# Router scores taken from the rows before the layer norm, the choice marked in place, token parts in natural column order

**Trace summary.** How to read it: one execution, slowest core, us unless ns; L and a number is a source line. 1 busy time by engine, 2 the same in 40 slices (tenths; PEclk the granted TensorE clock), 3 DMA queues, 4 the chain that set the end, 5 groups by cost and what they waited for, 6 DMA issues and landing times.

```text
span 1379.3 us, 20721 instructions
## 1 busy us (share of the span) xinstructions
PE 1309.4 (95%) x8104; PEld 975.9 (71%) x8104; DVE 776.9 (56%) x1462; ACT 563.9 (41%) x1012; POOL 109.4 (8%) x130
## 2 busy tenths in 40 slices
PE   7989999999899999999989999999999988999997
PEld 7867444444686764344339988899998876999985
DVE  3976312112578651112145799877775676577766
ACT  4563211211446431111124335276654473466552
POOL 1030000000001200000002362000000011000000
PEclk9999999999999989999998999999999999999999
DMA  9338899999744579999997437685756520656630
GB/s 304 134 149 331 352 421 421 421 421 421 244 151 183 217 289 423 421 421 421 421 384 233 147 102 116 153 272 183 243 213 209 182 70 1 214 183 198 245 136 31
DMA packets 130072, 347.64 MB, mean 252 GB/s; under 512 B 10277, under 2 KB 86331, under 8 KB 105412
## 3 DMA queue, kind: packets, MB, share of 16 engines
q1 hardware_dynamic: 125232, 332.29, 63.9%
q0 software_dynamic: 3888, 13.55, 4.3%
q10 hardware_dynamic: 868, 0.63, 0.1%
HBM read 342.25 MB, written 4.19 MB: 251 GB/s over the span
## 4 chain that ended last, share of the span: by engine, by line
PE 70%; DVE 14%; DMA 7%; SPq 4%; ACT 2%; issue 2%; POOL 0%; DVEq 0%; ACTq 0%
PE bank L2032 12%; PE bank L1857 9%; PE bank L1858 8%; PE bank L1859 8%; PE bank L2043 6%; SPq L664 4%; DMA slot<-in_w_up 4%; PE bank L2366 3%; PE bank L2370 3%; PE bank L2368 3%; DMA slot<-in_ffn_w_in 2%; PE bank L1742 2%; PE bank L1808 2%; PE bank L1869 1%; DVE ln_stats L1190 1%
## 5 line engine op out<-in xcount | busy, mean ns | idle before, releaser
L1857 PE MATMUL bank<-x_high,w_high 128*128 128x256 f32 x1040 | 295.7, 284 | 0.0
L1858 PE MATMUL bank<-x_low,w_high 128*128 128x256 f32 x1040 | 294.4, 283 | 0.0
L1859 PE MATMUL bank<-x_high,w_low 128*128 128x256 f32 x1040 | 294.3, 283 | 0.0
L793 ACT ACTIVATE w_high<-slot 128x1024 fp32r<-128x1024 f32 x214 | 215.6, 1054 | 178.5 <-PE bank L1859 78.9
L2032 PE MATMUL bank<-slot,arena 128*64 128x512 f32 x976 | 223.0, 592 | 1.6 <-DMA slot<-in_w_up 1.6
L1857 PEld LDWEIGHTS bank<-x_high,w_high 128*128 128x128 f32 x1040 | 199.7, 192 | 1.8 <-issue 1.7
L1858 PEld LDWEIGHTS bank<-x_low,w_high 128*128 128x128 f32 x1040 | 199.8, 192 | 0.1
L1859 PEld LDWEIGHTS bank<-x_high,w_low 128*128 128x128 f32 x1040 | 199.7, 192 | 0.0
L2032 PEld LDWEIGHTS bank<-slot,arena 128*64 128x64 f32 x976 | 73.3, 137 | 142.5 <-issue 142.3
L1635 DVE TENSOR_TENSOR w_low<-slot,w_high 128x1024 fp32r<-128x1024 f32 x88 | 104.0, 1222 | 58.2 <-ACT w_high L793 58.2
L1456 DVE TENSOR_TENSOR arena<-arena,bank 128x512 f32<-128x512 f32 x16 | 11.0, 688 | 200.9 <-PE bank L2032 200.9
(11 more groups left out here) (345 smaller groups left out, 2196.9 us busy)
## 6 DMA issues: line engine op xcount, KB each, us to landing
slot<-in_w_gate SPq DMA_DIRECT2D x62, 1024.0 KB, 19.6
slot<-in_w_up SPq DMA_DIRECT2D x60, 1024.0 KB, 19.0
slot<-in_w_down SPq DMA_DIRECT2D x60, 1024.0 KB, 18.7
slot<-in_ffn_w_in SPq DMA_DIRECT2D x44, 1024.0 KB, 7.5
slot<-in_ffn_w_out SPq DMA_DIRECT2D x22, 1024.0 KB, 5.0
slot<-in_hgrn_w_in SPq DMA_DIRECT2D x16, 1024.0 KB, 6.7
slot<-in_w_in SPq DMA_DIRECT2D x10, 1024.0 KB, 9.8
slot<-in_w_o SPq DMA_DIRECT2D x8, 1024.0 KB, 4.9
```

The source lines that it names most:

```text
L793: return nc.scalar.activation(dst, src, ACT.Copy)
L1857: mm(dst, high[:, k, :], x_high[:, k, :], start=(k == 0), stop=False)
L1858: mm(dst, high[:, k, :], x_low[:, k, :], start=False, stop=False)
L1859: last = mm(dst, low[:, k, :], x_high[:, k, :], start=False, stop=(k == KD - 1))
```

**Starting point.**

| | before |
|---|---|
| median of three runs | 1381.02 us |
| the profiled execution: own time, span | 1381.08 us, 1379.3 us |
| PE, DVE, ACT, POOL busy, share of the span | 95%, 56%, 41%, 8% |
| mean granted clock of TensorE | 0.981 |
| routing of the first layer, from the projection's last matmul to the last low part | 129.2 to 146.2 us |
| the same of the second layer begins | 356.5 us later |
| load queue waiting for the low parts (slot of `x_tok`) | 14.0 us |
| DMA rate in 185 to 220 us | 421 GB/s, engines full |

**Computes.**

```python
for l in range(2):
    mix = hybrid_mixer(x, w_in[l], ...)                    # two kinds of attention
    x = layer_norm(ALPHA * x + mix, ln1_g[l], ln1_b[l])    # 256 tokens x 1024
    ffn = grouped_moe(x, router_w, router_bias, w_gate[l], w_up[l], w_down[l])
    x = layer_norm(ALPHA * x + ffn, ln2_g[l], ln2_b[l])
# two more layers follow (gated recurrence, windowed attention, each with a convolved MLP)

def grouped_moe(xt, ...):                                  # 16 experts in 4 groups, FF 512
    aff = sigmoid(xt @ router_w)
    biased = aff + router_bias
    group_score = sum(top_k(biased by group of 4, 2))
    g_sel = argmax(group_score)                            # one group for each token
    e_idx = top_k(where(in_group, biased, -inf), 2)        # two experts in it
    wts = aff[e_idx] / sum(aff[e_idx])
    act = silu(xt @ w_gate) * (xt @ w_up) * gates
    return act @ w_down
```

**Change tried.**

- The router's product takes the rows as they enter the norm. The router's matrix is scaled by the norm's gain on GpSimd; the sums over its columns (of gain times matrix and of offset times matrix) come from TensorE in the mixer (`sums`). VectorE puts mean, reciprocal deviation and sums together behind the product, on 16 columns a tile (`negated_logits`).
- TensorE transposes tile 0 in the middle of the projection's last blocks, and tile 1 right behind them.
- The best value is replaced in place by a mark, and the marks are compared, in place of indices compared with index tables.
- The token parts are written in natural column order; the gathering product reads every fourth column as its weights.
- The scaling of the rows for the residual (`res`) moves from VectorE to GpSimd. The dummy matmuls behind the router's product are 5 and 1 (before 1, 4 and 2).
- Four more small loads at the start bring the norm's gain and offset for two layers (32 rows).

```diff
+        router_both = carve([("used", 64, T), ("both", KD, 2, E)])["both"]
...
-        def spread(tokens, t):
-            return tokens[:, t, :].rearrange("p (h q c) -> p h c q", h=2, c=4)
-        def grouped(tokens, t):
-            return tokens[:, t, :].rearrange("p (h c q) -> p h c q", h=2, c=4)
+        def spread(tokens, t, k):
+            return tokens[:, t, :].rearrange("p (h q c) -> p h c q", h=2, c=4)[:, k // 4, k % 4, :]
...
+            def scale_router(l):
+                for i in range(2):
+                    by = norm_gain[l][i].unsqueeze(2).to_broadcast([P, KD, E])
+                    nc.gpsimd.tensor_tensor(router_both[:, :, i, :], router[:, :, :], by, ALU.mult).then_inc(sem("router_both"), 1)
+                pool.wait_ge(sem("router_both"), 2 * l + 2)
+                by = norm_gain[l][0].unsqueeze(2).to_broadcast([P, KD, E])
+                nc.gpsimd.tensor_tensor(router[:, :, :], router[:, :, :], by, ALU.mult).then_inc(sem("router_scaled"), 1)
+            def scaled_tokens(l):
+                for t in range(NT):
+                    pool.wait_ge(sem("ln_done"), 4 * l + t + 1)
+                    for g in range(2):
+                        produced(pool, (l, f"yxT{t}{g}"))
+                    nc.gpsimd.tensor_scalar(res[:, t, :], x_tok[:, t, :], ALPHA, None, ALU.mult).then_inc(sem("res_ready"), 1)
...
-            def high_rows(t, half=slice(0, 2)):
-                copy(grouped(tok_high, t)[:, half], spread(x_tok, t)[:, half]).then_inc(sem("tok_high"), 1)
...
+            def high_rows(l, t):
+                for h, ready in enumerate(("ln_half", "ln_done")):
+                    act.wait_ge(sem(ready), 4 * l + t + 1)
+                    copy(tok_high[:, t, 512 * h:512 * (h + 1)], x_tok[:, t, 512 * h:512 * (h + 1)]).then_inc(sem("tok_high"), 1)
...
                 half(0, 0)
                 half(0, 1)
-                std_of(2 * l, 1)
-                act.wait_ge(sem("ln_done"), 4 * l + 1)
-                high_rows(0, slice(0, 1))
-                nc.scalar.activation(loaded_table[:, :], eps[:, 0:1], ACT.Sigmoid)
+                high_rows(l, 0)
                 half(1, 0)
                 half(1, 1)
-                high_rows(0, slice(1, 2))
+                std_of(2 * l, 1)
+                nc.scalar.activation(loaded_table[:, :], eps[:, 0:1], ACT.Sigmoid)
...
-                b = produced(act, (l, "logit"))
-                drained(nc.scalar.activation(aff[:, :, :], b[:, 0:NT * E].rearrange("p (t e) -> p t e", t=NT), ACT.Sigmoid), (l, "logit"))
-                act.wait_ge(sem("ln_done"), 4 * l + 2)
-                high_rows(1)
+                act.wait_ge(sem("logits_ready"), l + 1)
+                nc.scalar.activation(aff[:, :, :], logits[:, :, :], ACT.Sigmoid, scale=-1.0).then_inc(sem("aff_ready"), 1)
+                high_rows(l, 1)
...
+                    scaled = x_tok if routed else res
+                    link(V.scalar_tensor_tensor(scaled[:, t, :], res[:, t, :], ln_mv[:, t, 0:1], ln_gb[:, 0, :], ALU.subtract, ALU.mult))
...
+            def negated_logits(l):
+                b = produced(dve, (l, "logit"))
+                for t in range(NT):
+                    last = V.scalar_tensor_tensor(logits[:, t, :], router_sums[:, 0, :], ln_mv[:, t, 0:1], b[:, E * t:E * (t + 1)], ALU.mult, ALU.subtract)
+                drained(last, (l, "logit"))
+                evacuated(dve, (l, "logit"))
+                for t in range(NT):
+                    last = V.scalar_tensor_tensor(logits[:, t, :], logits[:, t, :], ln_std[:, t:t + 1], router_sums[:, 1, :], ALU.mult, ALU.subtract)
+                last.then_inc(sem("logits_ready"), 1)
...
-            def low_rows_of_tokens(l, t, half=slice(0, 2)):
-                dve.wait_ge(sem("tok_high"), 3 * l + (3 if t else half.stop))
-                V.tensor_tensor(grouped(tok_low, t)[:, half], spread(x_tok, t)[:, half], grouped(tok_high, t)[:, half].bitcast(F32), ALU.subtract)\
-                    .then_inc(sem("tok_low"), 1)
...
+            def low_rows_of_tokens(l, t, h, cols):
+                dve.wait_ge(sem("tok_high"), 4 * l + 2 * t + h + 1)
+                V.tensor_tensor(tok_low[:, t, cols], x_tok[:, t, cols], tok_high[:, t, cols].bitcast(F32), ALU.subtract).then_inc(sem("tok_low"), 1)
...
-                V.tensor_scalar(res[:, :, :], x_tok[:, :, :], ALPHA, None, ALU.mult).then_inc(sem("res_ready"), 1)
-                low_rows_of_tokens(l, 0, slice(0, 1))
-                evacuated(dve, (l, "logit"))
+                    dve.wait_ge(sem("router_in"), 48)
+                    dve.wait_ge(sem("pool_set2"), 2)
...
-                def argmax(src, n):
+                def mark_best(src, n):
                     for t in range(NT):
                         last = V.max(best[:, t, :], src[:, t, :])
                     link(last)
+                    link(V.tensor_copy(only[:, n - 1, :, 0:n], best[:, :, 0:n]))
                     for t in range(NT):
-                        last = V.max_index(besti[:, t, :], best[:, t, :], src[:, t, :])
+                        last = V.match_replace(src[:, t, :], only[:, n - 1, t, :], src[:, t, :], PICKED)
                     link(last)
-                    link(V.tensor_copy(bestf[:, :, 0:n], besti[:, :, 0:n]))
-                argmax(gscore, 1)
-                for t in range(NT):
-                    last = V.tensor_scalar(chosen[:, t, :], gidx[:, :], bestf[:, t, 0:1], 1.0, ALU.is_equal, ALU.subtract)
-                link(last)
-                link(V.scalar_tensor_tensor(biased[:, :, :], chosen[:, :, :], -NEG, biased[:, :, :], ALU.mult, ALU.add))
-                argmax(biased, 2)
-                for t in range(NT):
-                    last = V.tensor_scalar(gates[:, t, :], eidx[:, :], bestf[:, t, 0:1], None, ALU.is_equal)
-                link(last)
-                for t in range(NT):
-                    last = V.scalar_tensor_tensor(chosen[:, t, :], eidx[:, :], bestf[:, t, 1:2], gates[:, t, :], ALU.is_equal, ALU.add)
-                last.then_inc(sem("chosen_ready"), 1)
+                mark_best(gscore, 1)
+                link(V.tensor_scalar(penalty[:, :, :], gscore[:, :, 0:GROUPS], PICKED / 2, NEG, ALU.is_ge, ALU.mult))
+                by_group = penalty[:, :, :].rearrange("p t g -> p (t g)").unsqueeze(2).to_broadcast([P, NT * GROUPS, EPG])
+                link(V.tensor_tensor(v, v, by_group, ALU.add))
+                mark_best(biased, 2)
+                V.tensor_scalar(chosen[:, :, :], biased[:, :, :], PICKED / 2, None, ALU.is_lt).then_inc(sem("chosen_ready"), 1)
...
-                low_rows_of_tokens(l, 0, slice(1, 2))
+                low_rows_of_tokens(l, 0, 1, slice(512, D))
...
-                        low_rows_of_tokens(l, 1)
-                evacuated(dve, (l, "rank"))
...
+            def transpose_rows(l, t, g):
+                evacuated(pe, (l, f"y{t}{g}"))
+                b = reuse(pe, (l, f"yxT{t}{g}"))
+                for c in range(4):
+                    last = nc.tensor.transpose(b[:, tok(c)], res[:, t, tok(4 * g + c)], ident[:, :])
+                done(last, (l, f"yxT{t}{g}"))
...
+                    if h == 0:
+                        for g in range(2):
+                            transpose_rows(l, 0, g)
...
+                pe.wait_ge(sem("router_scaled"), l + 1)
+                done(product(b[:, 0:2 * E], lambda c: ones[:, :], lambda c: router_both[:, c, :, :].rearrange("p i e -> p (i e)"), KD), (l, "sums"))
...
-                scores, b_rank = reuse(pe, (l, "logit")), reuse(pe, (l, "rank"))
-                for t in range(NT):
-                    for g in range(2):
-                        pe.wait_ge(sem(("ln_half", "ln_done")[g]), 4 * l + t + 1)
-                        b = reuse(pe, (l, f"yxT{t}{g}"))
-                        for c in range(4):
-                            last = nc.tensor.transpose(b[:, tok(c)], x_tok[:, t, tok(4 * g + c)], ident[:, :])
-                        done(last, (l, f"yxT{t}{g}"))
-                    for c in range(KD):
-                        if c % 4 == 0:
-                            evacuated(pe, (l, f"yxT{t}{c // 4}"))
+                def part(t, g):
+                    evacuated(pe, (l, f"yxT{t}{g}"))
+                    for c in range(4 * g, 4 * g + 4):
                         last = mm(scores[:, E * t:E * (t + 1)], xT[:, c, tok(t)], router[:, c, :], start=(c == 0), stop=(c == KD - 1))
-                        if t == 0 and c == KD - 1:
-                            busy(b_rank, 1)
-                done(last, (l, "logit"))
-                b = b_rank
-                busy(b, 4)
+                    return last
+                transpose_rows(l, 1, 0)
+                scores = reuse(pe, (l, "logit"))
+                part(0, 0)
+                transpose_rows(l, 1, 1)
+                part(0, 1)
+                part(1, 0)
+                done(part(1, 1), (l, "logit"))
+                b = reuse(pe, (l, "rank"))
+                busy(b, 5)
                 pe.wait_ge(sem("chosen_ready"), l + 1)
```

(134 more changed lines are left out.)

**Estimate beforehand.** VectorE was taken to set when the experts begin, with loads the limit behind it. Routing's 4.6 us, less 1.5 for sums, plus 0.75 for clock, gave about 3.9 us faster: 1377.1 us, range 1372.5 to 1382.5 us.

**Outcome.** The kernel now needs 1.4% more time.

| | before | after |
|---|---|---|
| median | 1380.47 us (4 runs) | 1398.26 us (4 runs) |
| ratio of after to before, 95% interval | | 1.0143 [1.0124, 1.0163] |
| profiled execution: own time, span | 1381.08 us, 1379.3 us | 1397.44 us, 1395.6 us |
| PE, DVE, ACT, POOL busy | 95%, 56%, 41%, 8% | 95%, 55%, 40%, 9% |

The kernel became 17.8 us slower where 3.9 us faster had been forecast. First, the routing of the first layer in the timeline of the kernel after. The columns and the operations are those of the earlier trace rows.

A forecast was written before the change was run, and what follows sets the result against it.

The forecast's parts named there:

- 2.3 us a layer from routing: Routing on VectorE in each layer: earlier choice, shorter choice and cheaper low parts together save 2.3 us, 4.6 us in all.
- 1.5 us for new sums: Second layer's mixer, where TensorE is full: the added sums, 1.96 us a layer, are charged 1.5 us; the first layer hides them.
- 0.75 us of clock: Second layer's routing, clock at 0.69: without a wait before the transposes it may stay up, worth 1.5 us, counted at half.
- the sentence on the other side: Strongest counter-case: strided weights at half pace, 2 us a layer, sums exposed at 4 us, norm delayed; about 1385 us.
- behind routing the loads are the limit: After routing: loads bound the kernel, running full later in the stage but at 0.90 in 146 to 185 us.
- The choice: Choice of experts on VectorE, 4.1 us to its last operation: loses its index tables, some 0.8 us.
- the low parts: Low parts on VectorE: 1024 columns cost 1.22 us instead of 2.00; with the half ahead, 1.2 us saved.
- The transposes in the middle of the projection: Middle transposes, 1.3 us: push the projection's second half, and so the norm, by about 0.5 us.
- the choice began: Start of the choice on VectorE: expected 0.3 us earlier than 137.22 us, despite the later norm and four added small operations.
- what routing saves comes out at the layer's end: End of each layer: routing's saving should appear there, up to 3.9 us of idle DMA.

**Why the prediction was wrong.**

**The main cause is the gathering product, whose weights are read at every fourth column (16 bytes apart).** A load of 128 such columns took 332 ns against 188 ns, so a gather of 32 matmuls took 7.53 us against 3.78 us. This alone, put into the kernel before, made it 22.9 us slower (1402.46 us beside 1379.61 us); taken out of the changed kernel it left 1376.05 us. The price stands at a step of 16 bytes (235 ns for a matmul with its load) and of 32 bytes (242 ns) but not of 8 (3.86 us for 32, 121 ns); the runs at 8 and 32 bytes gather other columns than the experts' weights belong to, and only their time counts. The Trainium skill (SBUF - State Buffer, in the section on the DMA port swizzle, note on cachelines) states that SBUF has lines of 16 bytes and that two hits in a line are needed for full bandwidth; by that rule the runs agree: two elements of a line are read at 8 bytes, one at 16 and at 32. The same note of the Trainium skill goes on that fp32 can be strided by 4 for free; there the runs disagree, as a step of 4 elements was already dear. That lines of 16 bytes are the reason is inferred from these four steps; a step of 12 bytes and other number formats were not tried. The Trainium skill (TensorE: Matmul & The Clock Gate, LDWEIGHTS) gives the load's time by its number of columns alone, which is 107 ns for 128; the unstrided pace of 118 ns allows that, though no run shows whether the load or the matmul sets it. For strided weights the runs disagree, since the same 128 columns took 235 ns a matmul and load.

**The step that failed** is the one that put no price on this in the sum. The sum (2.3 us a layer from routing, less 1.5 us for new sums, plus 0.75 us of clock, together 3.9 us) had no term for the gathers at all. The strided weights stood only in the sentence on the other side, at 2 us a layer for the first tokens and 1385 us in all. Two things were wrong there:

- Its count: it took the first gather alone. Three more stand in each layer between the pairs; these six, at 3.75 us more each, are 22.5 us, of which 20.5 us came out in the two stretches of the eight pairs of experts. Even for the first gather 2 us was low: it went from about 3.8 to 7.76 us.
- Its premise, under which the others would cost nothing: that behind routing the loads are the limit, so that TensorE would have room in the later pairs. DMA was full there, at 421 GB/s, but TensorE waited for a load only once a layer in the kernel before, for 0.8 us. The stage of the pairs is TensorE's own length: 205 us, and 215 us with the strided weights, of whose 11.3 us for three gathers 10.24 us came out at the layer's end. The run at every second column, which entered the stage 2.69 us early and left it 2.75 us early, shows the same from the other side. A full queue and a full TensorE ran side by side, and the chain's stretch through the queue hid how short the wait was.

These are rows of the kernel before: a window of the first layer's pairs (length, busy time of PE, its weight loads, DVE, ACT, POOL, then clock, DMA share, GB/s), TensorE's wait for a load (us in total, times, longest), and the chain's stretch through the queue (start us, us).

```profile
220.00:255.00 35.00, 35.00 (x184) 15.72 (x182) 6.13 (x9) 7.03 (x13) 0.00 (x0) 1.00 1.01 420
```

```profile
PE bank L2032 <- DMA slot<-in_w_up: 0.8, 1, 0.8
```

```profile
310.13 27.64 DMA slot<-in_w_up
```

**What was right.** The routing terms were close. The choice was forecast to lose 0.8 us and lost 0.85 (4.08 to 3.23 us); the low parts were forecast at 1.2 us less and came at 1.17 less (1.08 and 2.00 to 0.69 and 1.22 us). The transposes in the middle of the projection were said to push the norm by 0.5 us and did: from tile 0's first half row to tile 1's last one, as they enter the norm, it took 7.23 us before and 7.72 after, and 7.23 and 7.70 in the second layer. The last low part ended 2.2 us earlier against 2.3 forecast, counted from the kernel's start; but the trace of the changed kernel was 0.55 us late already at tile 0's first half row (122.96 in place of 122.41 us). Counted from that row the choice began 0.64 us earlier (0.3 forecast) and the last low part ended 2.7 us earlier. Without the strided reads the rest of the change was worth 3.6 us with low parts still written permuted, and 5.6 us (one run, 1374.01 us) with them in natural order and weights at every second column. That what routing saves comes out at the layer's end was forecast too, but from idle DMA time between 146 and 185 us; it came out because TensorE, and not the loads, sets the length behind it.

**A term with a wrong size.** The sums in the second layer's mixer were charged 1.5 us. Their 16 matmuls took 1.87 us on a busy TensorE:

```profile
426.93 1.87 PE L1777 MATMUL bank<-arena,ones 128*128 128x32 f32 x16
```

From the start of the first layer's last additions to tile 0's first half row in the second layer's norm the changed kernel took 124.18 us and the kernel with strided weights alone, which has no sums, 123.09 us, both with 6.8 us of half clock (1.2 GHz); the run at every eighth column, with sums and as much half clock, took 124.29 us. So the sums cost some 1.1 us there, by these three traces.

**The clock.** The forecast that the second layer's routing may keep its clock came true in the trace of the changed kernel: 0.69 became 1.00 and routing with the first gather was 1.97 us shorter although that gather was some 4 us longer. That the change does this is not shown, and by the other traces it was luck. In two runs with the same router and the same early transposes (parts written permuted; every eighth column) the clock fell to half in just this routing, and in the kernel before with strided weights alone, which routes the old way, it did not (in this order; columns as in the window above):

```profile
490.00:497.00 7.00, 7.00 (x15) 3.62 (x15) 6.37 (x31) 2.80 (x5) 4.40 (x4) 0.51 1.00 415
```

```profile
501.00:507.00 6.00, 6.00 (x10) 2.82 (x10) 5.44 (x30) 1.27 (x3) 4.40 (x4) 0.50 1.01 419
```

```profile
488.00:512.00 24.00, 22.41 (x112) 16.67 (x111) 21.80 (x60) 6.54 (x12) 0.00 (x0) 1.00 0.90 369
```

The rest of the kernel, with no changed code, was another 3.4 us shorter, with 14.3 us of half clock in place of 25.3. The clock need not be the cause: the kernel before with strided weights alone took 663.5 us for that rest, 2.1 us less than the kernel before, with as much half clock (25.0 us).

**What to carry to other kernels.**

A rearrangement moved from the engine that writes a tile to the one that reads it is paid once for each read: here 2.3 us of low parts were saved on the writes and some 30 us of TensorE's time spent on eight times 32 weight loads (an estimate, eight times 3.75 us). Count all the readers, and ask of each how far apart its elements lie in bytes. And full DMA engines are no proof that the consumer has slack: look for its waits on them (0.8 us a layer here) before hiding a cost under the loads.

**What the runs showed of the hardware.**

- Reading fp32 weights at a step of 2 elements (8 bytes) cost almost nothing, and at 4 or 8 elements the pace halved: 118, 121, 235 and 242 ns for each load with its 256-column matmul at steps of 1, 2, 4 and 8 elements. The record of the load itself rose from 188 to 198, 332 and 339 ns.
- VectorE and ScalarE also pay for steps of four: the 512-column subtraction took 1.08 us permuted and 0.69 us plain, the 512-column copy of the high part 1.10 to 1.15 us permuted and 0.61 to 0.64 us plain.
- GpSimd took 2.77 us to scale 1024 columns, where VectorE did 2048 in 1.23 us. It lay off the chain. A 16-column VectorE operation that ran just as GpSimd began on the second tile took up to 0.83 us, where the same operation otherwise took 0.22 us; the coincidence was seen in both layers and not tested.
- Before the transposes that follow the first layer's experts, TensorE started 1.60 us after its data in the kernel before, and as late in the runs with parts permuted and at every second column; in the three kernels with weights at every fourth or eighth column it started 0.04 us after it. The profile shows nothing that it waited for; the cause stays open.
